# Block-doubling inverse of a gated delta rule: the transposed factor made by TensorE transposes and ScalarE copies at each level, instead of by a second product

## The diff under test

At levels 1 to 5 TensorE first transposes the four heads of `X_t` into G[3], and ScalarE copies them into `XT_t`. The product that corrected `XT_t`, and VectorE's subtraction of it, stay at the last level alone; at the first five levels they are gone.

```diff
--- before.py
+++ after.py
@@ -243,7 +243,7 @@
             fab_split_hi fab_split_lo fab_padded fab_done fab_evac fab_turned fab_k fab_dve fab_act fab_lg fab_cum rows_t rows_ready
             acc_free_act conv_step q_turned q_conv fq_ready sq_ready ssq_done rs_ready k_ready v_ready q_ready
             step_in bm_ready dif_ready d_ready er_ready qdec_ready scores_done tok_done tok_evac ks_done up_ready attn_ready
-            lt_done x_ready upb_ready y_done ys_ready z_done xt_final xr_done vn_ready vnt_ready kv_done s_decayed state_ready
+            lt_done xt_turned xt_ready x_ready upb_ready y_done ys_ready z_done xt_final xr_done vn_ready vnt_ready kv_done s_decayed state_ready
             o_done oss_ready ygdn_ready
             crow0 crow1 crow2 crow3 fox_s_done fox_m_ready fox_p_ready fox_v_done fox_vt_ready fox_pt_done fox_pt_ready
             fox_pv_done fox_o_ready fox_ss_ready fox_y_ready
@@ -667,6 +667,8 @@
                     if l == 0:
                         pe.wait_ge(S["tok_evac"], n + 1)
                     pe.wait_ge(S["x_ready"], n * NL + l + 1)
+                    if l:
+                        turn(G[3], X_t).then_inc(S["xt_turned"], 1)
                     pe.wait_ge(S["upb_ready"], n * NL + l + 1)
                     per_head(G[2], by_head(Upb[l % 2]), by_head(X_t)).then_inc(S["y_done"], 1)
                     run(stream, 5)
@@ -674,6 +676,8 @@
                         ada_sums(ADA_UPTO[8 + 2 * n])
                     if l == 4 and gdn:
                         sum_squares(2 + GRP + c)
+                    if l:
+                        pe.wait_ge(S["xt_ready"], n * (NL - 1) + l)
                     pe.wait_ge(S["ys_ready"], n * NL + l + 1)
                     b = LEVELS[l]
 
@@ -683,8 +687,9 @@
                     for h in range(GRP):
                         o = slice(h * 64, (h + 1) * 64)
                         if l < NL - 1:
-                            mm(G[4][:, o], XT_t[:, h * P:(h + 1) * P], half(Ys_t, h, 0), start=True, stop=True)
-                        last = mm(G[3][:, o], Ys_t[:, h * P:(h + 1) * P], half(XT_t, h, 1), start=True, stop=True)
+                            last = mm(G[4][:, o], XT_t[:, h * P:(h + 1) * P], half(Ys_t, h, 0), start=True, stop=True)
+                        else:
+                            last = mm(G[3][:, o], Ys_t[:, h * P:(h + 1) * P], half(XT_t, h, 1), start=True, stop=True)
                     last.then_inc(S["z_done"], 1)
                     run(stream, 5)
                 pe.wait_ge(S["xt_final"], n + 1)
@@ -1064,6 +1069,9 @@
                     v_post(head - 1)
                 hi(part + 1)
                 for l in range(NL):
+                    if l:
+                        act.wait_ge(S["xt_turned"], n * (NL - 1) + l)
+                        A(XT_t, G[3][:, :], ACT.Copy).then_inc(S["xt_ready"], 1)
                     act.wait_ge(S["y_done"], n * NL + l + 1)
                     A(Ys_t, G[2][:, :], ACT.Copy).then_inc(S["ys_ready"], 1)
                     if l == 1 + 2 * g:
@@ -1627,11 +1635,10 @@
 
                     v.wait_ge(S["z_done"], n * NL + l + 1)
                     v.wait_ge(S["x_ready"], n * NL + l + 1)
-                    ins = TT(half(XT_t, 1), half(XT_t, 1), packed(G[3]), ALU.subtract)
                     if l < NL - 1:
                         TT(half(X_t, 0), half(X_t, 0), packed(G[4]), ALU.subtract).then_inc(S["x_ready"], 1)
                     else:
-                        ins.then_inc(S["xt_final"], 1)
+                        TT(half(XT_t, 1), half(XT_t, 1), packed(G[3]), ALU.subtract).then_inc(S["xt_final"], 1)
                     if l == 3 and g == 0:
                         ada_take(ADA_UPTO[unit] // 4)
                     if g == 0:
```

## The computation

```python
low = jnp.where(tri_strict, jnp.einsum("bnhcd,bnhsd->bnhcs", k_beta, kc) * decay, 0.0)
a_mat = low + jnp.eye(CHUNK)
rhs = jnp.concatenate([v_beta, k_beta * jnp.exp(gc)[..., None]], axis=-1)
sol = lax.linalg.triangular_solve(a_mat, rhs, left_side=True, lower=True, unit_diagonal=True)
u, w = sol[..., :DV], sol[..., DV:]
def step(state, inp):                       # lax.scan over the chunks
    q_i, k_i, u_i, w_i, a_i, gl_i = inp
    v_new = u_i - einsum(w_i, state)
    o_i = einsum(q_i, state) + einsum(a_i, v_new)
    return state * gl_i + einsum(k_i, v_new), o_i
```

## The kernel as it stood

| | |
|---|---|
| time, median of 3 | 1433.19 us (1432.87 to 1436.9) |
| profiled execution, span of its slowest core | 1437.5 us |
| spans of the 8 cores | 1421.2 to 1437.5 us |
| TensorE matmul busy | 1214.5 us (84%) |
| VectorE busy | 1031.9 us (72%) |
| ScalarE busy | 672.5 us (47%) |
| GpSimd busy | 222.9 us (16%) |
| DMA | 326.87 MB, mean 227 GB/s |

### Its profile

One profiled execution on the slowest core, in us unless ns is written; L12 is line 12 of the kernel. 1 busy time (PEld: TensorE's weight loads), 2 busy tenths in 40 slices (PEclk: granted clock), 3 DMA queues, 4 the chain that ended last, 5 costly groups with the idle time before them and its releaser, 6 DMA issues. The chain is left out here.

```text
span 1437.5 us, 15499 instructions; the slowest of 8 cores (1421.2 to 1437.5 us)
## 1 busy us (share of the span) xinstructions
PE 1214.5 (84%) x5790; PEld 871.1 (61%) x5790; DVE 1031.9 (72%) x1521; ACT 672.5 (47%) x842; POOL 222.9 (16%) x154
## 2 busy tenths in 40 slices
PE   0787798699998998898898999986899998888885
PEld 0232476577787887787787787654555554545543
DVE  1266757777867766666777778587899997777777
ACT  4231456544432332412112324476677776666666
POOL 2011300000023312213312100000022222212210
PEclk9899799899999998999999999997999999999998
DMA  9987679868743242355564686789999999999994
GB/s 245 288 263 248 207 242 276 230 189 239 205 125 95 73 142 88 101 148 155 159 208 137 188 266 219 217 258 305 319 309 314 311 303 309 311 309 321 304 309 158
DMA packets 210698, 326.87 MB, mean 227 GB/s; under 512 B 5586, under 2 KB 71298, under 8 KB 210046
## 3 DMA queue, kind: packets, MB, share of 16 engines
q1 hardware_dynamic: 208000, 316.06, 71.5%
q0 software_dynamic: 2016, 5.60, 2.1%
q10 hardware_dynamic: 608, 4.23, 0.9%
HBM read 325.31 MB, written 0.56 MB: 227 GB/s over the span
## 5 line engine op out<-in xcount | busy, mean ns | idle before, releaser
L1343 DVE TENSOR_TENSOR w_lo<-raw,w_hi 128x1024 fp32r<-128x1024 f32 x208 | 252.4, 1243 | 65.4 <-ACT w_hi L919 64.4
L919 ACT ACTIVATE w_hi<-raw 128x1024 fp32r<-128x1024 f32 x216 | 221.7, 1054 | 142.2 <-DMA raw<-w_in 83.6
L1343 DVE TENSOR_TENSOR w_lo<-raw_ffn,w_hi 128x1024 fp32r<-128x1024 f32 x170 | 212.8, 1287 | 54.7 <-ACT w_hi L919 54.3
L919 ACT ACTIVATE w_hi<-raw_ffn 128x1024 fp32r<-128x1024 f32 x192 | 198.7, 1056 | 102.3 <-PE acc L474 36.4
L1377 DVE SCALAR_TENSOR_TENSOR ada_acc<-raw,cond,ada_acc 128x512 f32<-128x512 f32 x275 | 227.9, 829 | 21.1 <-DMA raw<-w_ada 12.4
L449 PE MATMUL acc<-x_hi,w_hi 128*128 128x512 f32 x512 | 214.5, 419 | 0.5 <-DVE w_lo L1343 0.5
L451 PE MATMUL acc<-x_lo,w_hi 128*128 128x512 f32 x512 | 211.0, 412 | 0.0
L453 PE MATMUL acc<-x_hi,w_lo 128*128 128x512 f32 x512 | 210.1, 410 | 0.0
L470 PE MATMUL acc<-w_hi,h_hi 128*66 128x512 f32 x352 | 143.2, 407 | 34.8 <-DVE w_lo L1343 29.3
L472 PE MATMUL acc<-w_lo,h_hi 128*66 128x512 f32 x352 | 141.5, 402 | 0.0
L474 PE MATMUL acc<-w_hi,h_lo 128*66 128x512 f32 x352 | 141.1, 401 | 0.0
(11 more groups left out here) (289 smaller groups left out, 1871.7 us busy)
## 6 DMA issues: line engine op xcount, KB each, us to landing
raw<-w_ada SPq DMA_DIRECT2D x84, 1024.0 KB, 6.5
raw_ffn<-w_up SPq DMA_DIRECT2D x67, 1024.0 KB, 17.4
raw<-w_in SPq DMA_DIRECT2D x56, 1024.0 KB, 6.7
raw_ffn<-w_down SPq DMA_DIRECT2D x29, 1024.0 KB, 17.4
raw<-w_up SPq DMA_DIRECT2D x21, 1024.0 KB, 17.6
raw<-w_out SPq DMA_DIRECT2D x16, 1024.0 KB, 7.1
raw<-w_down SPq DMA_DIRECT2D x15, 1024.0 KB, 16.9
raw_early<-w_ada SPq DMA_DIRECT2D x12, 1024.0 KB, 15.3
```

What stands on the lines that cost most here:

```text
L919: A(part_at(w_hi, part), src_of(part), ACT.Copy).then_inc(S["hi_ready"], 1)
L1343: TT(part_at(w_lo, part), src_of(part), part_at(w_hi, part).bitcast(F32), ALU.subtract)\
```

## Expected

TensorE's own time was taken to bound the delta rule's levels: 0.95 us saved less 0.56 added is 0.39 a level, 15.6 us in all, taken as 13. So 1433 - 13 = 1420 us, between 1411 and 1430.

## Measured

Run time went down by 1.5%.

The changed kernel takes 1414.73 us in the median against 1433.19 us, 18.5 us less; the ratio is 0.985 (95% interval 0.9817 to 0.9883), 17 to 26 us faster. Executions of any of these kernels fall into a faster and a slower state, and the ratios compare the faster ones alone. Timed once more, with the kernel before beside it on one chip, it gave 0.9852 (0.98 to 0.9904). The forecast was 1420 us, between 1411 and 1430.

What follows compares the result with a forecast made beforehand.

Steps and rivals of the forecast that it cites:

- TensorE sets the pace of the levels: Delta rule's steps: TensorE's matmuls cover 38.14 and 34.66 us of two 40 us stretches, so its own time counts first.
- Eight products of 64 columns take 1.90 us, so half of them 0.95: TensorE at five of six levels: half of the eight products go, saving 0.95 us a level.
- Four transposes take 0.56 us: TensorE at five of six levels: the added transposes of X_t cost 0.56 us a level.
- So 0.39 us a level, 15.6 us, and 13 us after a discount for switching: TensorE, 5 levels of 8 steps: 0.39 us less each, 15.6 us, taken as 13 for switching between kinds of matmul.
- ScalarE's 24 us of copies hide: ScalarE: 40 new copies of 597 ns, 24 us, run while Y is computed, about 1 us, and so mostly hide.
- The way to a slower kernel: ScalarE's queue holds new copy and second product at most levels: 24 us less 13 gained, 1444 us; slower with 0.04.
- A shorter chain gives something where a step waits for it: Delta rule's level chain: where a step waits for it, it is shorter by about 0.4 us and the 421 ns subtraction.
- The gain reaches the end nearly whole: Behind the delta rule's stage: everything starts when it ends, weight loads are released by use, so nearly all 13 us remain.

## Looking back

### Why the prediction was right, and where its terms were off

The prediction said that the kernel gets 13 us faster, to 1420 us, by TensorE's own time. The kernel took 1414.7 us instead of 1433.2, ratio 0.985 (0.9817 to 0.9883), inside the forecast range of 1411 to 1430 us. The main cause is what TensorE no longer computes. With the dropped product put back into the changed kernel, its result unused, the kernel was 33 us slower than the changed one (ratio 1.0082 to the kernel before); with the transposes made a second time it was 14 us slower (0.9951). Saved product less added transposes is the gain. The stage of the delta rule's steps shrank from 390.4 to 374.8 us: its TensorE busy time fell by 17.6 us, from 353.8 to 336.2, and the time without a matmul rose by 2.4.

Point by point:

**TensorE sets the pace of the levels.** Right. In the kernel before TensorE never waited for the subtraction on X_t, since five projection matmuls stand between a level's links. Giving the next level its X_t 0.42 us sooner in the kernel before, by swapping the two subtractions, changed nothing (1.0009, 0.9985 to 1.0033). Putting the 40 subtractions back into the changed kernel left its stage at 374.1 us.

**Eight products of 64 columns take 1.90 us, so half of them 0.95.** Slightly off. The four that are left take 1.01 us up to the next load, because a block's first pair takes 0.34 us instead of 0.22; but 0.11 us of that comes back behind the block. Eight delay what follows by 1.78 us and four by 0.89, so the saving is 0.89 us a level.

**Four transposes take 0.56 us.** Their spacing is 0.57, but the cost is less. They stand directly ahead of the Y product, which then takes 0.89 us and not 1.00: the edge is paid once for both. The transposes cost 0.45 us a level, and four more behind them 0.42.

**So 0.39 us a level, 15.6 us, and 13 us after a discount for switching.** The discount is the term that failed. Switching between kinds of matmul lost nothing that wasn't given back: 0.89 less 0.45 is 0.44 us, and the level got shorter by that in the median (4.99 to 4.55 us). Forty times 0.44 is 17.6 us, which is what TensorE's busy time lost. In the mean a level got 0.39 us shorter, 15.7 us in 40, and the stage 15.6 us: some 2 us went into longer waits and not into switching. That the stage came out at the undiscounted 15.6 us to the tenth is luck: the saving was larger than reckoned, and the waits took about as much back.

**ScalarE's 24 us of copies hide.** Right in the main. The copy into XT_t runs while TensorE makes Y, and ScalarE still waits 0.30 us for Y afterwards. With the copy made twice the stage was 1.5 us longer, where 24 us of copies had been added. The way to a slower kernel, ScalarE's queue holding the second product at most levels, came about only at the third level of three steps, and it was there before: on the slowest core of either trace TensorE waited 3.2 us for ScalarE's copies at these places before the change and 4.4 after.

**A shorter chain gives something where a step waits for it.** Not shown. The time without a matmul in the stage was 36.8 us before and 39.2 after: it didn't shrink. With VectorE's 40 subtractions put back the stage was no longer, so the work that VectorE lost bought nothing by itself.

**The gain reaches the end nearly whole.** It did, and more. The medians lie 18.5 us apart and the ratio says 17 to 26, where the stage gave 15.6. One part of the difference can be named. Behind the last level the eight output products of the last four heads ran in 3.4 us before and 1.9 after. TensorE's weight loads of one core before:

```profile
789.30 0.55 PEld L704 LDWEIGHTS G<-work 128*128 128x128 f32 x2
789.73 0.55 PEld L703 LDWEIGHTS G<-work,qn 128*128 128x128 f32 x2
```

And the same instructions after:

```profile
776.71 0.30 PEld L709 LDWEIGHTS G<-work 128*128 128x128 f32 x2
776.93 0.30 PEld L708 LDWEIGHTS G<-work,qn 128*128 128x128 f32 x2
```

Their spacing went from 0.43 to 0.22 us. The granted clock in the two stretches reads (after the busy times, before the DMA share) 0.52 and 1.00, that is near the lower of its two levels, 1.2 GHz, and at the upper, 2.4 GHz:

```profile
789.10:792.50 3.40, 3.40 (x17) 3.40 (x17) 1.39 (x3) 0.00 (x0) 0.00 (x0) 0.52 1.05 278
```

```profile
776.50:778.40 1.90, 1.90 (x17) 1.90 (x18) 1.42 (x3) 0.00 (x0) 0.00 (x0) 1.00 1.09 321
```

In the 4 us ahead of either TensorE had the same waits and was busy 2.4 us. From the stage's end to the first attention score it was 11.5 us before and in the kernel with the swapped subtractions, and 9.9 after (median of the 8 cores): 1.6 us. All 8 cores of the first two traces had the lower clock there, and 1 of 8 in the trace after. But the changed kernel with the product back, the slowest of all, had the upper clock on all 8 cores, and the one with the transposes twice fell below it on all 8. So this isn't a saving that belongs to the change, and why the clock fell in the one and not in the other is open.

The spans of the two traces differ by more, 27.6 us, and the rest is not shown to be the change. The feed-forward matmuls ran 396.2 us in the trace before and 391.1 after, at about 311 and 316 GB/s of each core's memory traffic with a DMA share of 1.00. But in the kernel before with its two subtractions swapped, which is no faster than before, they ran 388.5 us at about 318 GB/s. The stage also began 3.4 us earlier after (395.3 us into the span against 398.7, medians of the 8 cores), and as early with the swapped subtractions (395.1), but at 398.4 us in the changed kernel profiled again. Stage and clock together give 17.2 us, near the 18.5 us between the medians. Whether there is more, up to the 21.5 us of the ratio, is not settled.

Of the instructions themselves: a product of two such tiles is two of TensorE's instructions in the trace and a transpose is one; the Y product of four heads takes 0.89 us and the transposes of the same width cost 0.45. The Trainium skill, FP8 and Floating Point Precision, section TensorE Precision Notes, says that a true 32-bit product makes four passes through the array. The traces here show two recorded instructions for each and don't show passes. The Trainium skill, TensorE: Matmul & The Clock Gate, section Part 4: PE-mode transpose, says that a transpose turns a full 128x128 tile in one shot and leaves it in PSUM, to be copied out; the trace agrees, one instruction of TensorE for a tile and 0.60 us of ScalarE for the copy of four. With twice as many transposes the mean granted clock between 400 and 770 us was 0.96, against 0.95 in the changed kernel on the same chip. The same section of the Trainium skill says that transposes don't count as activity for the clock as other matmuls do; in this stage, where they stand among other matmuls, no run shows a loss by it.

### What to carry to other kernels

Where another engine's work is covered by filler matmuls, count only what TensorE itself issues: a product that exists to keep a second, transposed copy up to date can cost more than transposing the first copy, here 0.89 against 0.45 us a level, if an engine with idle time does the copy out of PSUM. Count a block of matmuls by how far it delays what stands behind it, not up to the next load: 1.01 us by the second way was 0.89 by the first. Before crediting a shorter chain, read how long the busiest engine waits for its link: where it never waits, 16.8 us of removed work bring nothing. Take the median or the mean over all levels and cores: one level of the kernel before, read alone, took 4.89 us where the median is 4.99, and that is a quarter of the effect here. Compare stages between traces, not spans: the feed-forward stage, which waits for memory traffic, differed by 2% between traces with the same work in it.

### What the runs showed of the hardware

- Small 32-bit matmuls of one kind follow each other at a steady pace at the upper clock: a product of 64 or of 128 columns every 0.22 us (two instructions), a transpose of 128x128 every 0.11 us (one instruction, eight against four: 0.42 us more). Halving the columns from 128 to 64 saved nothing.
- A block among projection matmuls takes 0.11 us more at its start, and as much comes back behind its end. Eight products of 64 columns delay what follows by 1.78 us and four by 0.89.
- The feed-forward stage, whose DMA engines are busy throughout (a DMA share of 1.00), took 396.2 us in one trace and 388.5 in another, with the same work in it. Whether the chip or the run makes this difference is not shown.
- The granted clock was at half in the eight output products behind the sweep on all 8 cores of the trace before and on 1 of 8 after: 3.4 against 1.9 us for the same eight pairs of loads, behind 4 us that were alike in busy time.
